# New order of the steps between the first and second tile of a decoder layer, with the weight loads of the setup issued in three groups

### What is the reference?

```python
mod = silu(c) @ w_ada + b_ada                      # six parts of 1024 columns
sh1, sc1, ga1, sh2, sc2, ga2 = split(mod, 6)
h = rms(x, g_pre1) * (1 + sc1) + sh1
xb, gb, pb = split(h @ w_in, 3)                    # 512 columns each
xc = causal_conv4(xb)
r, i = sigmoid(xc @ w_a + b_a), sigmoid(xc @ w_i + b_i)   # the gates
a = exp(-8 * r * softplus(-lam))
hr = scan(a, sqrt(1 - a*a) * i * xc)               # along the sequence
m = concat(hr * gelu(gb), pool(pb) @ w_pool) @ w_out
x = x + ga1 * rms(m, g_post1)
h2 = rms(x, g_pre2) * (1 + sc2) + sh2
u, g = split(causal_conv3(h2 @ w_up), 2)
y = x + ga2 * rms((gelu(u) * g) @ w_down, g_post2)
```

### What was edited?

Setup: GpSimd issues the second third of `w_in` after the weights of `ada(0)` have landed, and the last third, `w_pool` and all that follows after those of `ada(1)`. TensorE: the turning of tile 1 and `Q(1, 0)` come first, then `ada(2)`, `Q(1, 1)`, `ada(3)`; `ada(4)` moves behind the first gates of tile 1, and `bcast(2)` behind `Q(1, 2)`. `ada(3)` uses bank 0 in place of bank 6, and waits are renumbered for that. ScalarE evicts all four turned blocks before the first `mult`. VectorE takes up `ada(2)` after the first convolution of tile 1 and `ada(3)` at the end of tile 0. GpSimd squares the decay and does the adds of the pooling before it waits for `ada(2)`, and the load of `ada(5)` comes after the cast for the first gates.

```diff
--- before.py
+++ after.py
@@ -331,7 +331,7 @@
         WIDE = {0: 0, 2: 1, 3: 2}
 
         def ada_bank(pi):
-            return {1: 4, 2: 6, 3: 6, 5: 4}.get(pi, 0)
+            return {1: 4, 2: 6, 5: 4}.get(pi, 0)
 
 
         ADA_SLOT = (0, 1, 2, 0, 1, 0)
@@ -414,9 +414,9 @@
                 if pi == 2:
                     need(a_th, 4)
                 elif pi == 3:
-                    need(v_ada, 3)
+                    need(a_T, 8)
                 elif pi == 4:
-                    need(a_T, 8)
+                    need(v_ada, 4)
                 elif pi == 5:
                     need(a_P, 8)
                 if pi in (1, 4):
@@ -506,7 +506,7 @@
                 if k >= 2:
                     need(v_rw, sub(k - 2, 2) + 1)
                 if k == 1:
-                    need(v_ada, 4)
+                    need(v_ada, 3)
                 for gate in range(2):
                     ins = pe.matmul(ps[:, 6 + gate, 0:N], lhsT=wg_sb[:, 2 * q + gate, :], rhs=xcb[:, q % 2, 0:N], start=True, stop=True)
                 ins.then_inc(p_Gt, 1)
@@ -636,8 +636,10 @@
                 if k == 0:
                     shift_in(1)
                 if k == 1:
+                    ada(4)
+                Q(k, 2)
+                if k == 1:
                     bcast(2)
-                Q(k, 2)
                 gates(k, 1)
                 Q(k, 3)
                 if k >= 1:
@@ -656,13 +658,12 @@
                 P(k, 2)
                 P(k, 3)
                 if k == 0:
-                    ada(2)
                     for i in range(4):
                         T(1, i)
                     Q(1, 0)
+                    ada(2)
+                    Q(1, 1)
                     ada(3)
-                    Q(1, 1)
-                    ada(4)
                     continue
                 if k == 1:
                     bcast(3)
@@ -940,10 +941,10 @@
                 evX(k, 1)
                 evG(k, 1)
                 tanh(k, 0)
+                evX(k, 2)
+                evG(k, 2)
                 if k == 1:
                     spread(2, G1)
-                evX(k, 2)
-                evG(k, 2)
                 tanh(k, 1)
                 if k >= 2:
                     sq2(k - 2, 2)
@@ -974,11 +975,9 @@
                     rstd1(1, 0, 4)
                     for q in range(4):
                         decay(k, q)
-                    evT(1, 0)
-                    evT(1, 1)
+                    for i in range(4):
+                        evT(1, i)
                     mult(0, 0)
-                    evT(1, 2)
-                    evT(1, 3)
                     mult(0, 1)
                     evX(1, 0)
                     sq1(2, 0)
@@ -1306,9 +1305,9 @@
             conv_of(0, 0)
             ev_bin(1)
             for k in range(NT):
+                conv_of(k, 1)
                 if k == 1:
                     ev_ada(4)
-                conv_of(k, 1)
                 resid(k - 2, 3)
                 if k >= 1:
                     n1(k + 1, 0)
@@ -1337,8 +1336,6 @@
                     n1(1, 1)
                 n1(k + 1, 2)
                 n1(k + 1, 3)
-                if k == 0:
-                    ev_ada(2)
                 if k >= 2:
                     n2(k - 2, 2)
                     n2(k - 2, 3)
@@ -1355,13 +1352,15 @@
                 mix(k, 1)
                 conv_of(k + 1, 0)
                 if k == 0:
-                    ev_ada(3)
+                    ev_ada(2)
                 btB(k, 2)
                 btB(k, 3)
                 scan(k, 2)
                 scan(k, 3)
                 mix(k, 2)
                 mix(k, 3)
+                if k == 0:
+                    ev_ada(3)
             resid(NPT - 1, 3)
             n2(NPT - 1, 0)
             n2(NPT - 1, 1)
@@ -1519,7 +1518,9 @@
             wi = w_in_sb[:].rearrange("p c k n -> p (c k n)")
             g.dma_start(out=wi[:, 0:4096], in_=w_in[:, 0:4096]).then_inc(d_win[0], 16)
             g.dma_start(out=wg_sb[:].rearrange("p k n -> p (k n)"), in_=wg_d).then_inc(d_wg, 16)
+            g.wait_ge(d_ada[0], 16)
             g.dma_start(out=wi[:, 4096:8192], in_=w_in[:, 4096:8192]).then_inc(d_win[1], 16)
+            g.wait_ge(d_ada[1], 16)
             g.dma_start(out=wi[:, 8192:12288], in_=w_in[:, 8192:12288]).then_inc(d_win[2], 16)
             g.dma_start(out=wpool_sb[:].rearrange("p k n -> p (k n)"), in_=wpool_d).then_inc(d_wpool, 16)
             ada(2)
@@ -1559,19 +1560,20 @@
                     tail_p(k, 2)
                 tail_p(k, 3)
                 if k == 0:
-                    g.wait_ge(p_ada, 3)
-                    g.dma_start(out=w_out_sb[:].rearrange("p k n -> p (k n)"), in_=w_out).then_inc(d_wout, 16)
                     g.wait_ge(v_n1, 8)
                 for q in range(4):
                     decay2(k, q)
+                pool_adds(k, 3)
                 if k == 0:
-                    ada(5)
-                pool_adds(k, 3)
+                    g.wait_ge(p_ada, 3)
+                    g.dma_start(out=w_out_sb[:].rearrange("p k n -> p (k n)"), in_=w_out).then_inc(d_wout, 16)
                 hstate(k, 0)
                 hstate(k, 1)
                 if k < NPT:
                     xcast(k + 1, 0)
                     tail_c(k + 1, 0)
+                if k == 0:
+                    ada(5)
                 hstate(k, 2)
                 hstate(k, 3)
             load_u(0)
```

### Where does the old version spend its time?

The page is one execution under the profiler, slowest core; times in us unless marked ns, Lnnn a source line. Parts: engine busy times, 40 slices in busy tenths (PEclk is TensorE's granted clock), DMA queues, the critical chain, the costliest instruction groups (busy, mean ns, idle before and its releaser), DMA issues.

```text
span 867.2 us, 12904 instructions; the slowest of 8 cores (856.5 to 867.2 us)
## 1 busy us (share of the span) xinstructions
PE 728.8 (84%) x3731; PEld 344.1 (40%) x3800; DVE 531.5 (61%) x809; ACT 450.3 (52%) x860; POOL 257.9 (30%) x315
## 2 busy tenths in 40 slices
PE   0248574997978657599999999999999999999996
PEld 0024122433433333245445454544545444444442
DVE  0025436468797867578888888888888842222232
ACT  3016561777887666376666666666666631111211
POOL 2001027163563623124443433343343320000000
PEclk9969677899999969699999999999999999999999
DMA  8999956043873607932164252112120253223221
GB/s 184 173 168 208 219 114 129 28 117 129 198 220 95 186 25 211 178 103 50 25 122 98 47 100 40 35 26 49 26 49 2 49 193 111 98 106 136 98 98 73
DMA packets 58533, 93.52 MB, mean 108 GB/s; under 512 B 29632, under 2 KB 38220, under 8 KB 57440
## 3 DMA queue, kind: packets, MB, share of 16 engines
q0 software_dynamic: 10848, 35.52, 23.8%
q1 hardware_dynamic: 47064, 55.56, 21.5%
q10 hardware_dynamic: 552, 1.62, 0.6%
HBM read 101.87 MB, written 19.53 MB: 140 GB/s over the span
## 4 chain that ended last, share of the span: by engine, by line
PE 71%; issue 7%; DVE 6%; DMA 6%; ACT 4%; POOL 3%; another core or an unknown queue 2%; SPq 0%; DVEq 0%; ACTq 0%; POOLq 0%
PE ps L599 36%; PE ps L622 17%; DMA sb_stage<-w_ada 4%; PE ps L497 4%; PE ps L560 2%; PE ps L478 2%; PE ps L434 2%; PE ps L432 1%; PE ps L613 1%; DVE sb_rt L1219 1%; DMA sb_wu<-w_up 1%; PE ps L540 1%; POOL sb_mbuf L1489 1%; POOL sb_pAB L1442 1%
## 5 line engine op out<-in xcount | busy, mean ns | idle before, releaser
L599 PE MATMUL ps<-sb_h2raw,sb_wu 128*128 128x512 bf16 (+1 forms) x1726 | 333.4, 352 | 4.1 <-ACT sb_h2raw L746 1.7
L599 PEld LDWEIGHTS ps<-sb_h2raw,sb_wu 128*128 128x128 bf16 x1760 | 166.0, 97 | 171.0 <-issue 5.5
L1515 POOL TENSOR_TENSOR sb_fT<-sb_acc 128x510 bf16<-128x510 f32 (+1 forms) x110 | 122.6, 1115 | 218.7 <-ACT sb_acc L895 170.7
L1264 DVE SCALAR_TENSOR_TENSOR sb_acc<-ps,sb_vecs,sb_acc 128x510 f32<-128x510 f32 (+1 forms) x220 | 142.6, 667 | 53.5 <-ACT sb_acc L891 53.5
L891 ACT ACTIVATE sb_acc<-ps,sb_beff,sb_vecs 128x510 f32<-128x510 f32 x176 | 133.5, 777 | 72.5 <-PE ps L599 71.8
L1268 DVE SCALAR_TENSOR_TENSOR sb_acc<-ps,sb_vecs,sb_acc 128x510 f32<-128x510 f32 (+1 forms) x220 | 136.4, 662 | 0.1
L622 PE MATMUL ps<-sb_wdA,sb_fT 128*128 128x512 bf16 x565 | 126.4, 379 | 0.6
L1280 DVE SCALAR_TENSOR_TENSOR sb_rt<-ps,sb_stats,sb_G 128x1024 f32<-128x1024 f32 x16 | 20.5, 1284 | 110.6 <-ACT sb_stats L701 110.6
L622 PEld LDWEIGHTS ps<-sb_wdA,sb_fT 128*128 128x128 bf16 x576 | 56.4, 98 | 68.0
L902 ACT ACTIVATE sb_rt<-ps 128x1024 f32<-128x1024 f32 x16 | 16.4, 1024 | 121.9 <-PE ps L622 121.9
L497 PE MATMUL ps<-sb_hT,sb_w_in_sb 128*128 128x512 bf16 (+1 forms) x315 | 69.7, 382 | 7.6 <-ACT sb_hT L738 4.5
(11 more groups left out here) (179 smaller groups left out, 779.6 us busy)
## 6 DMA issues: line engine op xcount, KB each, us to landing
sb_stage<-w_ada POOLq DMA_DIRECT2D x6, 2048.0 KB, 62.6
sb_wu<-w_up POOLq DMA_DIRECT2D x22, 512.0 KB, 5.3
sb_x1l<-x1scr SPq DMA_DIRECT2D x17, 512.0 KB, 4.1
yp<-sb_x1l SPq DMA_DIRECT2D x16, 512.0 KB, 2.9
sb_xn<-xp SPq DMA_DIRECT2D x11, 512.0 KB, 7.0
sb_wdA<-w_down POOLq DMA_DIRECT2D x3, 1536.0 KB, 13.5
sb_xr<-xp SPq DMA_DIRECT2D x8, 512.0 KB, 6.0
x1scr<-sb_xr SPq DMA_DIRECT2D x8, 512.0 KB, 6.8
```

Source lines behind the costliest of these rows:

```text
L599: ins = pe.matmul(ps[:, u_bank(n) + h, 0:N], lhsT=wu[:, j % 4, kk, h, :], rhs=h2T[:, kk, c0:c0 + N], start=(kk == 0), stop=(kk == 7))
L1264: c[h] = ch.inc(v.scalar_tensor_tensor(out=a, in0=u_ps(n, h, 1), scalar=v_ffn(h, j, 1), in1=a, op0=ALU.mult, op1=ALU.add))
L1515: g.tensor_tensor(out=fT[:, j, c0:c0 + N], in0=acc[:, n % 3, 0, 0:N], in1=acc[:, n % 3, 1, 0:N], op=ALU.mult).then_inc(g_f, 1)
```

### How long did it take before?

| what | before |
|---|---|
| time, median of 3 runs | 870.18 us (868.55 to 873.65) |
| profiled execution, its own time | 868.7 us |
| its span on the slowest core (core 6) | 867.2 us |
| busy: TensorE, VectorE, ScalarE, GpSimd | 728.8, 531.5, 450.3, 257.9 us |
| 93 to 118 us of the span: TensorE busy, granted clock | 12.56 of 25 us, 0.66 |
| 118 to 153 us: TensorE busy, granted clock | 21.08 of 35 us, 0.71 |
| 153 to 200 us: TensorE busy, VectorE busy | 46.45 us, 27.49 of 47 us |
| 200 to 260 us: VectorE busy, TensorE busy | 52.76 us, 48.26 of 60 us |
| 380 to 800 us (feed-forward): TensorE busy | 416.04 of 420 us |

### What happened to the run time?

Run time went down by 1.6%.

The changed kernel takes 854.97 us, median of 4 runs (853.6 to 856.7), against 869.87 us for the kernel before on the same chip: a ratio of 0.9836, 95% interval 0.9814 to 0.9857, so 14.9 us or 1.6% less. The forecast was 848 us, range 837 to 861.

What follows compares the result with a forecast made beforehand. The prediction took TensorE, where the change acts, to be waiting on an order, neither full nor held by one busy engine. From 870.2 us it took 19 for the second gates and 3 for the setup: 848 us, range 837 to 861.

Steps and rivals of the forecast that it cites:

- turning tile 1 first carries the shift: TensorE in tile 1: T, no longer behind ada(2), starts near 98 us; Q(1, 0) about 17, second gates 19 us sooner.
- the cast as ready by the way: First gates of tile 1: near 129 us in place of 148.6, without the 11.2 us wait for GpSimd's cast.
- The wait that was expected: TensorE at ada(4): a new wait for VectorE to take up ada(3) at the end of tile 0's work, near 130 us.
- the held-back loads of the setup: Setup: holding later loads back leaves the first two weight loads more of the bandwidth, given 3 us.
- The sum of 22 us: Whole kernel: 19 us from the second gates of tile 1 plus 3 us from the setup, taken off 870.2 us.
- The shift at the second gates was carried to the end: After the second gates: TensorE busy almost without a gap up to 200 us, so the 19 us shift is carried on.
- The strongest way to the other side: Setup: DMA engines idle, ada(2)'s weights land over 20 us later than at 102, TensorE's clock falls: 875 us; slower given 0.06.

### Why the forecast had the right side and too large a size

**The main cause.** GpSimd's part of the change is enough for the whole gain. With GpSimd's new order alone in the kernel before, and all else as it was, the kernel took 855.41 us (ratio 0.9823, interval 0.9799 to 0.9847), as fast as the full change at 854.97 us (0.9836, 0.9814 to 0.9857). Before, GpSimd stood 19.2 us in front of the load of `w_out` and 14.9 us in front of that for `ada(5)`, each time until TensorE had freed the buffer, while its squares and adds, which needed neither, and the cast that the first gates of tile 1 on TensorE read stood behind. With them in front, the cast came at 126.0 in place of 147.3 us, and the second gates of tile 1, which follow the first ones and `ada(4)` on TensorE, on the mean of the cores at 140.7 in place of 153.6.

**The step that failed: turning tile 1 first carries the shift.** The forecast had the second gates of tile 1 start 19 us sooner because TensorE turns tile 1 ahead of `ada(2)`, and treated the cast as ready by the way. With the full change the turning did move 12.9 us (108.6 to 95.7 on the mean), and the first gates 21.2, to 122.0, where the forecast had them near 129. But with TensorE's, ScalarE's and VectorE's new order and the holds, and GpSimd's old order, the kernel took 862.87 us, 8.1 us less than before. The two parts do not add up: one alone gave 8 us, the other alone 15 to 16, both together 15. TensorE's order adds nothing on top of GpSimd's, because what it brings forward runs into the landing of the weights of `ada(4)`: with GpSimd's order alone TensorE took up `ada(4)` at 130.8 us on the mean, with the full change it stood waiting for the weights and took it up at 131.6. With `ada(4)` and the spreading behind it moved two steps on in the full change, the second gates started at 128.1 and the feed-forward 2.5 us sooner, at 334.1 in place of 336.6.

**The wait that was expected was there, for another reason.** The forecast had `ada(4)` wait until near 130 us for VectorE to take up `ada(3)`. VectorE did that at 121.0 us. TensorE waited on, 10.2 us in all, for the weights themselves, which landed at 131.0. They had landed at 130.4 in the kernel before too, where TensorE came for them only at 135.7, so no wait in the profile of that core gave them away. On the mean of the cores the landing was 127.5 us before, 131.4 with the full change, 130.1 without the held-back loads of the setup and 129.3 with the load of `w_out` issued only behind it: each of these accounts for one or two microseconds of it. That this landing lies near the 130 us at which the forecast put VectorE is luck, and by that luck the second gates, forecast at 139, started at 140.4 on the mean.

**Two terms were too large.** The sum of 22 us took 158.3 us for the second gates before, from the slowest core; the mean of the eight cores was 153.6. So the forecast shift of 19.3 us (158.3 less 139) was 13.2 (153.6 less 140.4): 4.7 of the missing 6.1 us are the choice of one core, 1.4 the later start. And the held-back loads of the setup were given 3 us; alone they gave 0.0017 of 871 us, 1.5 us (0.2 to 2.7 by the interval), and with the new order none, since the kernel without them took 854.55 us (0.9806, 0.9783 to 0.9828). They did not bring the first weights sooner: on the slowest core these landed at 38.7 us with the holds, at 38.8 us without them in the new order, and at 37.9 in the kernel before.

**What held.** The shift at the second gates was carried to the end as forecast: 13.2 us there, 13.2 us at the start of the feed-forward, 14.9 us in the time; the 1.7 us between these were not followed. On the slowest core of each trace 17.6 us at the second gates were 14.4 at the feed-forward (354.5 to 340.0). The strongest way to the other side, `ada(2)` landing over 20 us later than at 102, did not come: on the slowest core its weights landed at 56.5 + 42.7, 99.2 us, against 102.2 before, and on the mean of the cores at 99.3, where TensorE began with them at 99.4 before.

### What carries over to other kernels?

An engine's program is a queue: look for a wait that guards only a load, and see what independent work stands behind it. Moving 12 us of squares and adds, and with them the cast, in front of such waits gave here what a rearrangement of four engines gave. Before a chain is brought forward, read the landing of every load that it will meet, also of those that nobody waits for now; a landing that it must meet caps the gain. And when a sum subtracts a forecast time from one of before, take both from the mean over the cores or from the same core: here the slowest core alone made the shift 4.7 us too large.

### What did the runs show of the hardware?

A load lands when the slowest DMA engine has done its share, and here that was long after most of the bytes. The DMA view of the kernel before, 108 to 114 us in 40 slices, share of the 16 engines in tenths and GB/s:

```profile
DMA  9899867655432221111111111100000000000000
GB/s 259 205 232 205 191 137 150 123 96 96 82 55 55 55 41 27 27 27 27 27 27 27 27 27 27 27 14 14 14 14 14 14 14 14 14 14 14 14 14 14
```

The engines run dry one after another: 27 GB/s is left from 110.3 us, and 14 GB/s, half of it, from 111.9. An estimate from these steps is that 14 GB/s is one engine of the 16: the digit of the share falls from 1 to 0 there, and two of 16 are 0.13, one is 0.06. At that time the load for `ada(4)`, issued at 61.4, had 18.5 us to go:

```profile
L1388 POOL DMA_DIRECT2D sb_stage<-w_ada x1: 876/876/876, 61.4 to 61.4; - x1
...
DMA to landing us min/median/max: 69.0/69.0/69.0
```

From 116 us on the load of `w_out`, issued at 113.3, moves beside it. In the kernel in which that load waits for the landing, the view of the slowest core, 116 to 134 us in 40 slices, shows the end undisturbed:

```profile
GB/s 173 196 205 218 209 218 200 187 141 82 59 27 18 14 14 14 23 14 18 23 18 23 14 18 23 18 23 14 14 14 14 23 18 23 14 27 27 27 18 0
```

It is 14 to 27 GB/s from 121 us to the landing at 132.1. An idle share of the DMA engines of 0.89, as in the kernel before from 110 to 115 us, thus does not mean that all loads have landed. From issue to landing this load took 66.3 to 70.4 us on the eight cores of the kernel before. The Trainium skill, page "DMA: Bandwidth & Descriptors", section "Why a DMA increments its semaphore by 16 and not by 1", says that the engines of one transfer finish independently and that only the full 16 means that all data has landed; these traces agree, with the step from 27 to 14 GB/s and the landing at 130.4 us, and with the 11 us at 14 to 27 GB/s ahead of the landing at 132.1. The same page, section "Latency and other measured facts", says that engines 7 and 15 are usually slower than the others, with a guess at the cause; no trace here tells which engine was the last. Why that engine was behind, and whether the weights of `ada(4)` could land sooner if they were split or loaded from another queue, was not tried.
